# Modulation weights loaded as float32 and cast on chip slab by slab, with the mask tables made during that loading

### Which function is being tuned?

```python
mod_x = silu(c) @ ada_w + ada_b                 # (B, 3D): shift, scale, gate; D = 1024
sh_x, sc_x, g_x = split(mod_x, 3)
mod_c = silu(c_ctx) @ ada_w + ada_b             # the same for the context rows
xm = rmsnorm(x, norm_w) * (1 + sc_x) + sh_x     # x: (4, 4096, 1024)
cm = rmsnorm(ctx, norm_w) * (1 + sc_c) + sh_c
parts_x, (qx, kx, vx) = split_heads(xm @ w_in, rotary=True)
parts_c, (qc, kc, vc) = split_heads(cm @ w_in, rotary=False)
s_f, s_b = ctx_final_states(kc, vc, lg_f, lg_b)
# chunkwise retention in both directions; inside a chunk of 128 positions:
#   scores = (q @ k.T) * dmask,  dmask[i, j] = gamma**(i - j)    (the mask tables)
ret_x = bidir_retention(qx, kx, vx, lg_f, lg_b, s_f, s_b)
y_x = merge_branches(parts_x, ret_x, ...)       # conv branch, gates, output projection
return rmsnorm(x + g_x * y_x, final_norm_w)
```

### Which lines change?

The four slabs are loaded by SP as f32 into four areas of 2 MB, the first three at the start, the fourth behind the first rows; VectorE and ScalarE cast half a slab each into two bf16 buffers used in turn. `wk` waits for the third slab. The second pair of rows is issued behind the fourth slab, the third and fourth pair when its cast is done, since their buffers lie where it was (`WZB`). The load of `dpn` moves to the start, and `mask_tables()` from the fourth turn of the loop to between the casts of the second and the third slab.

```diff
-        adas = [buf(f"ada{i}", ST + i * 8192, [128, 8, 512], BF16) for i in range(4)] + \
+        adaf = [buf(f"adaf{i}", o, [128, 4096], F32) for i, o in enumerate((ST, ST + 16384, WB, WZB))]
+        adas = [buf(f"ada{i}", KT + (i % 2) * 8192, [128, 8, 512], BF16) for i in range(4)] + \
                [buf(f"ada{4 + i}", WB + i * 8192, [128, 8, 512], BF16) for i in range(2)]
...
-        for i in range(4):
-            wload(f"ada{i}", adas[i], ada_d[i])
-        wload("wk", wk, wk_d)
+        def ada_load(i):
+            P.dma("sp", lambda e: e.dma_start(out=adaf[i], in_=ada_d[i]), f"adaf{i}", writes=[f"adaf{i}"])
+
+        def ada_cast(i):
+            v = adas[i].rearrange("p k c -> p (k c)")
+            nm = [f"ada{i}_{q}" for q in range(2)]
+            for q in range(2):
+                own(nm[q], KT + (i % 2) * 8192 + q * 4096, 4096)
+            P.op("dve", lambda e: e.tensor_copy(out=v[:, 0:2048], in_=adaf[i][:, 0:2048]), reads=[f"adaf{i}"], writes=[nm[0]])
+            P.op("act", lambda e: e.activation(out=v[:, 2048:4096], in_=adaf[i][:, 2048:4096], func=AF.Copy), reads=[f"adaf{i}"], writes=[nm[1]])
+
+        P.dma("sp", lambda e: e.dma_start(out=dpn, in_=dpn_d[:, :]), "dpn", writes=["dpn"])
+        for i in range(3):
+            ada_load(i)
+        P.dma("pool", lambda e: e.dma_start(out=wk, in_=wk_d.rearrange("p (k c) -> p k c", k=8)), "wk", reads=["adaf2"], writes=["wk"])
...
         def mask_tables():
-            P.dma("sp", lambda e: e.dma_start(out=dpn, in_=dpn_d[:, :]), "dpn", writes=["dpn"])
-
...
-        for i in range(4):
-            load2(i, ("ada3",) if i else ())
-            if i < 2:
-                rope2(i)
+        load2(0)
+        rope2(0)
+        ada_load(3)
+        load2(1)
+        rope2(1)
+        ada_cast(0)
+        ada_mm(0, 7, 0)
+        ada_cast(1)
+        ada_mm(1, 7, 0)
+        mask_tables()
+        ada_cast(2)
+        ada_mm(2, 7, 0)
         sq2(0)
         scale2(0)
-        for i in range(4):
-            ada_mm(i, 7, 0)
+        ada_cast(3)
+        ada_mm(3, 7, 0)
+        load2(2)
+        load2(3)
         modT_part((0, 1), "modT", 7, 0)
...
-            if p == 3:
-                mask_tables()
             o_k(pr[0], 2)
```

### What did one profiled run look like?

The page is one execution under the profiler, slowest core; times in us unless marked ns, Lnnn a source line. Parts: engine busy times, 40 slices in busy tenths (PEclk is TensorE's granted clock), DMA queues, the critical chain, the costliest instruction groups (busy, mean ns, idle before and its releaser), DMA issues.

```text
span 925.5 us, 14783 instructions; the slowest of 8 cores (918.7 to 925.5 us)
## 1 busy us (share of the span) xinstructions
PE 826.9 (89%) x4856; PEld 405.0 (44%) x4856; DVE 443.5 (48%) x1053; ACT 383.8 (41%) x674; POOL 320.3 (35%) x341
## 2 busy tenths in 40 slices
PE   0385999989977899999988999999999999999995
PEld 0242445545534454444544444444444444444442
DVE  1177624656757665756633244433454512244435
ACT  0496756777556545555543212221222211222212
POOL 1053523555466444444420032112223243233331
PEclk9997999999999899999999999999999999999998
DMA  9994701950065000000402090543106070035143
GB/s 139 229 275 113 154 30 59 170 166 7 4 101 102 3 8 7 4 7 7 86 4 44 16 165 2 92 91 59 33 1 137 1 180 2 1 115 160 69 114 136
DMA packets 23425, 71.60 MB, mean 77 GB/s; under 512 B 2859, under 2 KB 9131, under 8 KB 21686
## 3 DMA queue, kind: packets, MB, share of 16 engines
q0 software_dynamic: 5904, 31.46, 20.4%
q1 hardware_dynamic: 17446, 39.20, 13.4%
HBM read 93.72 MB, written 8.39 MB: 110 GB/s over the span
## 4 chain that ended last, share of the span: by engine, by line
PE 73%; ACT 7%; DMA 7%; DVE 7%; issue 4%; POOL 2%; DVEq 0%; ACTq 0%; POOLq 0%; SPq 0%
PE P L961 51%; PE P L549 10%; PE P L1226 6%; DMA st<-ada_w 4%; DMA kz<-x 3%; ACT tm L944 2%; DVE vb L976 2%; PE P L657 1%; DVE xmt L464 1%; PE P L910 1%; DVE tm L796 1%; ACT st L869 1%; DVE tm L536 1%; ACT vb L435 1%; PE P L911 1%
## 5 line engine op out<-in xcount | busy, mean ns | idle before, releaser
L961 PE MATMUL P<-xmt,vb 128*128 128x512 bf16 x1280 | 283.1, 379 | 2.7 <-DVE wt L1125 1.8
L961 PEld LDWEIGHTS P<-xmt,vb 128*128 128x128 bf16 x1280 | 124.5, 98 | 152.3 <-issue 3.6
L549 PE MATMUL P<-wt,xmt 128*128 128x512 bf16 x688 | 163.9, 391 | 15.4 <-DVE xmt L464 9.6
L961 PE MATMUL P<-xmt,wt 128*128 128x512 bf16 x512 | 121.1, 385 | 3.8 <-ACT tm L944 2.0
L549 PEld LDWEIGHTS P<-wt,xmt 128*128 128x128 bf16 x688 | 65.8, 100 | 94.4 <-issue 25.2
L1128 POOL TENSOR_TENSOR kz<-tm,wt 128x1024 bf16<-128x1024 f32 x16 | 45.7, 2856 | 161.3 <-DVE wt L1125 161.3
L961 PEld LDWEIGHTS P<-xmt,wt 128*128 128x128 bf16 x512 | 49.3, 99 | 59.0 <-issue 8.1
L1205 DVE SCALAR_TENSOR_TENSOR tm<-tm,P 128x512 f32<-128x512 f32 x32 | 22.0, 688 | 87.5 <-PE P L961 87.5
L1207 POOL TENSOR_TENSOR st<-st,tm 128x512 bf16<-128x512 bf16 x32 | 39.8, 1244 | 65.8 <-DVE tm L1205 65.8
L961 PE MATMUL P<-vb,wt 128*128 128x512 bf16 x256 | 58.8, 379 | 4.1 <-DVE vb L976 4.1
L1081 DVE TENSOR_TENSOR wt<-P,wt 128x512 f32<-128x512 f32 x32 | 22.1, 692 | 82.0 <-ACT wt L1080 62.1
(11 more groups left out here) (160 smaller groups left out, 1141.7 us busy)
## 6 DMA issues: line engine op xcount, KB each, us to landing
kz<-x SPq DMA_DIRECT2D x24, 512.0 KB, 8.6
wt<-x SPq DMA_DIRECT2D x24, 512.0 KB, 4.4
vb<-w_conv POOLq DMA_DIRECT2D x16, 512.0 KB, 9.9
out<-wt SPq DMA_DIRECT2D x15, 512.0 KB, 3.0
st<-ada_w POOLq DMA_DIRECT2D x4, 1024.0 KB, 20.6
vb<-w_mix POOLq DMA_DIRECT2D x8, 512.0 KB, 10.7
cm<-rope SPq DMA_DIRECT2D x33, 64.0 KB, 3.4
wt<-w_v POOLq DMA_DIRECT2D x4, 512.0 KB, 7.3
```

The source lines that it names most:

```text
L549: ins = e.matmul(pf(bank)[:, 0:wid], lhsT=lhs_x(ch, k), rhs=w[:, k, c0_:c0_ + wid], start=(k == 0), stop=(k == 7))
L961: ins = e.matmul(pf(bank), lhsT=lhs(k), rhs=rhs(k), start=(k == 0), stop=(k == 7))
```

### How long did it take before?

| what | before |
|---|---|
| median of 3 runs | 927.28 us (925.75 to 927.38) |
| profiled execution | 927.01 us, span of its slowest core 925.5 us |
| TensorE matmul busy | 826.9 us (89%) |
| VectorE / ScalarE / GpSimd busy | 443.5 / 383.8 / 320.3 us |
| DMA queue 0 (GpSimd's) | 31.46 MB, 20.4% of 16 engines |
| DMA queue 1 (SP's) | 39.20 MB, 13.4% of 16 engines |
| chain that ended last | PE 73%, DMA 7%, ACT 7%, DVE 7%; `st<-ada_w` alone 4% |

### What was predicted before the run?

Where the change acts, the prediction took the kernel as bound first by DMA, then by ScalarE. It summed 927.3 - 12 + 1 = 916.3 us and predicted 916.5 us, with a range from 911.5 to 921.5.

### Faster or slower?

Faster: a run takes 1.0% less time than it did.

The changed kernel takes 917.45 us (median of 4 runs, 916.38 to 918.23) against 927.33 us before on the same chip, a ratio of 0.9896 with a 95% interval of 0.9879 to 0.9913. The profiled execution took 916.38 us, the span of its slowest core is 914.8 us. Ratios and means compare fast executions, a time alone is the median of all; only the trace of the kernel with the tables put back in the loop (first experiment) is of a slow one (944.47 us, a lower clock on two cores of one die), where the four cores of the other die give the same stage times within 0.3 us.

What follows compares the result with a forecast made beforehand.

Steps and rivals of the forecast that it cites:

- The main cause: Loop over foreign rows: moving the mask tables into the loading removes nearly all of about 12 us (10.2 + 1.7).
- the second slow pair: Loop: the pair behind the one with the mask tables takes 7.7 us against 6.0, counted as 1.7 us to win.
- The front: Loading before the loop: about even, perhaps 1 us later.
- its cast: Front: casting half of the fourth slab, 2048 columns, adds about 2.3 us on ScalarE.
- the first rows are scaled by then: Front: first rows squared and scaled before the fourth slab is there, no longer behind it, winning some 2 us.
- the landing: Front: fourth slab lands at 32 to 38 us instead of 35.9, from 332 GB/s and the key weights' share.
- the lead outlives the loop: Behind the loop: the gain should last, since the stages that follow are bound by TensorE.
- The strongest counter-case: Front: starved fourth slab, its cast, held row loads and delayed third cast cost some 15 us: 930 us; chance of slower 0.05.

Runs made afterwards that it cites:

- first experiment: Changed kernel with the mask tables back at the fourth turn of the loop, loads and casts kept: 929.69 us against 928.45 before, ratio 1.0012.

### Why was the prediction right in the whole, and where a term was off?

**The main cause, as forecast: the mask tables no longer stand in the loop.** The prediction read about 12 us of excess from the chain of waits, one pair of 16.2 us and one of 7.7 us among pairs of 6.0. Measured on the mean of eight cores, the loop over the foreign rows fell from 70.4 to 57.7 us, by 12.7. That this is the move of the tables and not the new loading was shown both ways. With the tables moved and the loading left as it was (their input `dpn` loaded by GpSimd's queue ahead of the slabs), the kernel took 917.24 us, 0.9888 of before (0.9873 to 0.9903); the whole change has 0.9896 (0.9879 to 0.9913). With the new loading and the tables left in the loop, it took 929.69 us, 1.0012 (1.0001 to 1.0022). The tables' move is all of the gain; the float32 loading with its casts brings nothing that can be measured, alone it costs 0.1%. It does decide where the tables' input can stand: with the old loading and that input in SP's queue, beside the slabs, the loop was as short (57.5 us) but began at 48.8 us, and the kernel took 922.47 us, 0.9933 of before.

**Part of the 12.7 us goes with the clock of TensorE.** While VectorE made the tables, TensorE was busy 2.69 of 10 us, and its granted clock was 0.81 in that stretch and 0.68 in the next, where it ran part of the time at 1.2 instead of 2.4 GHz. The pair behind the tables took 7.7 instead of 6.0 us. The timeline of the kernel before shows three groups of eight matmuls of one shape, ahead of the tables, behind them and 4.6 us later (start us, us, engine, line, operation, what, idle time before):

```profile
70.80 1.89 PE L599 MATMUL P<-kz,vb 128*128 128x512 bf16 x8
...
82.24 3.57 PE L549 MATMUL P<-wt,xmt 128*128 128x512 bf16 x8 [9.56 <-DVE xmt L464]
...
86.89 1.89 PE L549 MATMUL P<-wt,xmt 128*128 128x512 bf16 x8
```

Behind 9.56 us without work the eight matmuls took 3.57 instead of 1.89 us, and those 1.7 us are as much as the second pair took longer. With the tables back in the loop of the changed kernel the same dip was there again (0.50 in the stretch from 80 to 90 us); in the changed kernel that stretch has 1.00. The prediction had this in its sum because it took the second slow pair from the chain, not the tables' own duration on VectorE.

**The front, forecast as even or 1 us later, was 5.0 us later: this term was mis-sized.** Its parts: the fourth slab landed at 42.2 us, where 32 to 38 were forecast and 35.9 stood before (6.3 us later); its cast took 1.9 us (2.3 forecast); and 3.3 us came back, since the first rows are scaled by then (2 forecast): before, 4.5 us lay between the last product with the weights and the first modulation, after 1.2. The step that failed is the landing. It was worked out with 332 GB/s, read in a stretch of full load, from the first byte on. But the first slab was issued only at 3.4 us and took 11 us from there (247 GB/s over all transfers), and only the next two took 6.7 us each (323 GB/s); over the first 10 us the mean was 146 GB/s. And the key weights, released by the third slab, took their share from the fourth: in the three runs with the key weights held until the fourth slab had landed or been cast, it came 3.0 to 3.3 us earlier on the mean of eight cores (38.5 to 38.8 us instead of 41.8).

**The late fourth slab is the price of key weights that come in time.** Three runs moved the modulation forward, and little or nothing of it arrived. With the tables' move alone, their input ahead of the slabs, it started at 40.4 us, but the projection then waited for the key weights until 46.0 us and ScalarE for the second pair's rows until 47.3, and the sum of the keys came only 1.6 us before that of the changed kernel. With the new loading and the key weights behind the fourth slab's cast, modulation started at 42.6 us, but the key weights took 14.7 us beside the rows of the next pairs, the first projection started at 54.3 instead of 49.0 us, and the kernel took 922.04 us, 0.9932 of before (0.9918 to 0.9945) against 0.9896 for the change as it is. In the third, with the key weights waiting for the fourth slab itself, it started at 42.8 us, the key weights landed at 50.7, and the kernel took 921.46 us, 0.9920 of before; there the edit also held back the next rows, until 50.9 us. The loop begins when the last of slab, rows and key weights is there; in the changed kernel these come close together (42.2 us for the slab, 45.4 for the key weights), and in these runs moving one forward put another back.

**Why the total fitted all the same.** Forecast were 12 us off and 1 us on, 916.5 us. Measured were 12.7 off and 5.0 on, which is 7.7 off at the loop's end, and in the traced executions 8.8 off at the end of the mean core (921.4 to 912.6 us). That the lead outlives the loop is as forecast. Yet over the timed runs the gain is larger: 9.9 us in the medians, and 10.2 on the mean core (913.0 us in the four runs of the change, 923.2 in twelve of the kernel before). The cores of the traced execution of the kernel before were 1.8 us faster than those of the twelve, so about 1 us of the gain stands in no row of the traces; the new loading with the tables in the loop has the like of it, 4.4 us late at the sum of the keys but only 1.2 us slower. No run settles where it comes from. That some 3 of the front's extra 4 us were made up, by 0.7 us more from the loop, 1.1 behind it and this 1, was not forecast and is luck.

**The strongest counter-case did not come about.** It held that a late third cast and a starved fourth slab would throw the loop back by 15 us. The slab was late, by 6 us, and the tables did delay the third cast: the third slab was there at 27.9 us, VectorE's half of its cast began at 33.0. But that cast was done by 34.2 us, 8 us ahead of the fourth slab, and so cost nothing.

### What carries over to other kernels?

Look for work without an input from the loop that stands inside it once, and put a price on it from the chain of waits, pair against pair: the pair that carries it and the one behind, where TensorE's clock may still be low (0.68 here). Before work is moved into a loading phase, look at when its inputs land there: the same tables, with the loading left as it was, were worth 6 us with their small input in SP's queue beside the slabs, and 10.5 with the input ahead of the slabs. Where a loop needs several loads before it can begin, count from the last of them, not from the one that the chain names. And look at what stands behind a DMA issue that waits: when GpSimd waited until 39.75 us to issue the key weights, two small operations behind it came at 40.7 us and put ScalarE's half of the last cast off from 39.3 to 43.9 us.

### What did the runs show of the hardware?

Here two queues did not share the engines by halves. With the old loading, while GpSimd's four slabs were under way, the 256 KB of `dpn` on SP's queue took 11.8 us, 22 GB/s, while the DMA engines were busy to 0.78 in the first 10 us and to 1.00 in the next; on GpSimd's own queue ahead of the slabs they took 4.2 us, and in the changed kernel, where SP's queue has the slabs behind them:

```profile
wt<-dpn SPq DMA_DIRECT2D x1, 256.0 KB, 4.0
```

On this the Trainium skill, DMA: Bandwidth & Descriptors, section Queues, rings and completion order, says that each DMA engine goes round the queues that have work for it and changes only at the end of a packet. The traces agree in kind, since SP's queue kept moving; that the shares come out so unequal, the page doesn't say.

The load that casts was not a slow one here: the four slabs of before, 8.4 MB of reading, took 32.5 us with the first rows and some of the key weights beside them; as float32 they needed 38.8 us from the first issue (3.4 to 42.2), also with the first rows and part of the key weights. An estimate from the bytes moved in the two stretches, with what is cast counted double, is 9.8 MB and 11 to 12 MB of reading, or about 300 GB/s (280 to 310) both times.

The granted clock in the rows is no proof of the upper level ahead of TensorE's first change of clock. In the kernel before, the first eight matmuls of the key projection (at 44.69 us) took 3.57 us, as long as the eight behind the tables, though the row from 40 to 50 us has a granted clock of 1.00 there. No run shows why.
